# Expert-table gathers in turns of four rows instead of two

### What is the reference?

```python
def one(xb):                                   # 128 tokens
    q = (xb @ wq).reshape(PEER_BLOCK, PEER_HEADS, 2, PEER_HALF)
    s = jnp.einsum('thpd,hpnd->thpn', q, keys).astype(jnp.float32)
    s_top, i_top = lax.top_k(s, PEER_TOPK)
    ...                                        # idx: 16 experts per token and head
    g = jax.nn.softmax(best, axis=-1)
    ue = jnp.take(u_tab, idx, axis=0)
    ve = jnp.take(v_tab, idx, axis=0)
    act = jax.nn.gelu(jnp.einsum('td,thkd->thk', xb, ue).astype(jnp.float32), approximate=False)
    return jnp.einsum('thk,thkd->td', (g * act).astype(ve.dtype), ve)
```

### What was edited?

Each turn of a table is four rows long, and the wait in front of it asks for four free slots instead of two. The order of rows in a table, the slots, the number of gathers and everything on the other engines are as before.

```diff
-                    for s in range(0, TOPK, 2):
+                    for s in range(0, TOPK, 4):
                         if n < units:
                             if TOPK * n + s >= U_SLOTS:
-                                pool.wait_ge(u_used, TOPK * n + s + 2 - U_SLOTS)
+                                pool.wait_ge(u_used, TOPK * n + s + 4 - U_SLOTS)
                             pool.sem_inc(going, 1)
-                            for j in (s, s + 1):
+                            for j in range(s, s + 4):
                                 gather(u_row, u_in, T["peer_u"], n, j)
                         if n:
                             if TOPK * (n - 1) + s >= V_SLOTS:
-                                pool.wait_ge(v_used, TOPK * (n - 1) + s + 2 - V_SLOTS)
+                                pool.wait_ge(v_used, TOPK * (n - 1) + s + 4 - V_SLOTS)
                             pool.sem_inc(going, 1)
-                            for j in (s, s + 1):
+                            for j in range(s, s + 4):
                                 gather(v_row, v_in, T["peer_v"], n - 1, j)
```

### What does the profiler show before the change?

The page is one execution under the profiler, slowest core; times in us unless marked ns, Lnnn a source line. Parts: engine busy times, 40 slices in busy tenths (PEclk is TensorE's granted clock), DMA queues, the critical chain, the costliest instruction groups (busy, mean ns, idle before and its releaser), DMA issues. The chain is left out here.

```text
span 7726.5 us, 100218 instructions
## 1 busy us (share of the span) xinstructions
PE 5831.2 (75%) x37744; PEld 4138.3 (54%) x37744; DVE 4193.5 (54%) x8860; ACT 1922.6 (25%) x3652; POOL 2682.3 (35%) x2848
## 2 busy tenths in 40 slices
PE   4886778977567777878657768898775777888774
PEld 4765778856533333333256658897574333333331
DVE  2368223264476777777444572323635776767764
ACT  1345211132122222222114441112311222222221
POOL 0110000020067777777501100001101777777773
PEclk8998889978889999999979889998787999999998
DMA  5100111101599999999921102020025999999996
GB/s 214 35 32 12 66 66 65 57 0 47 213 356 407 405 403 405 407 401 408 350 84 35 38 27 77 33 88 34 3 98 220 408 408 404 404 404 402 406 407 265
DMA packets 467170, 1660.05 MB, mean 215 GB/s; under 512 B 48360, under 2 KB 113064, under 8 KB 455340
## 3 DMA queue, kind: packets, MB, share of 16 engines
q0 software_dynamic: 368640, 1342.34, 43.9%
q1 hardware_dynamic: 96622, 306.17, 10.6%
q10 hardware_dynamic: 1440, 5.24, 0.2%
HBM read 1638.71 MB, written 20.10 MB: 215 GB/s over the span
## 5 line engine op out<-in xcount | busy, mean ns | idle before, releaser
L1643 PE MATMUL ex_ps_y<-early,peer_small 128*128 128x512 f32 x5120 | 2372.2, 609 | 732.5 <-DMA early<-in_peer_v,ex_index 732.1
L1643 PEld LDWEIGHTS ex_ps_y<-early,peer_small 128*128 128x128 f32 x5120 | 937.7, 192 | 2086.3 <-DMA early<-in_peer_v,ex_index 1238.1
L1552 DVE CUSTOM_DVE_ANT_0 ring<-ring,ex_ps_h 128x1024 f32<-128x1024 f32 x1280 | 1519.1, 1220 | 812.3 <-DMA ring<-in_peer_u,ex_index 797.5
L1461 POOL DMA_INDIRECT ring<-in_peer_u,ex_index x1280 | 1220.0, 953 | 736.3 <-issue 293.7
L1461 POOL DMA_INDIRECT early<-in_peer_v,ex_index x1280 | 1225.2, 957 | 408.1 <-issue 375.8
L1603 ACT ACTIVATE peer_small<-ident,ex_w 128x128 f32<-128x128 f32 x1280 | 448.3, 393 | 934.7 <-PE ex_ps_y L1643 933.7
L845 POOL TENSOR_TENSOR rec_k<-rec_k,rec_bounds 128x256 f32<-128x256 f32 x80 | 69.2, 865 | 983.0 <-ACT rec_k L834 982.9
L473 POOL MEMSET conv_u<- 128x8 f32 x2 | 0.2, 112 | 1079.4 <-POOLq L79 1079.4
L639 POOL TENSOR_TENSOR att_qs<-att_q,ring 128x512 f32<-128x512 f32 x16 | 20.2, 1263 | 958.3 <-DMA att_lam_in<-in_lam 813.2
L107 DVE TENSOR_TENSOR mg_wl<-ring,mg_wh 128x2048 fp32r<-128x2048 f32 (+1 forms) x54 | 111.0, 2056 | 353.5 <-ACT mg_wh L211 353.2
L1596 ACT ACTIVATE ex_act<-ex_dot 128x16 f32<-128x16 f32 x80 | 17.2, 216 | 1124.6 <-DVE ex_dot L1552 1124.6
(11 more groups left out here) (330 smaller groups left out, 13233.2 us busy)
## 6 DMA issues: line engine op xcount, KB each, us to landing
ring<-in_w_in SPq DMA_DIRECT2D x36, 2048.0 KB, 12.4
ring<-in_mod_w SPq DMA_DIRECT2D x16, 2048.0 KB, 19.8
ring<-in_w_branch SPq DMA_DIRECT2D x12, 2048.0 KB, 8.2
early<-in_mod_w SPq DMA_DIRECT2D x12, 2048.0 KB, 20.4
ring<-in_w_in SPq DMA_DIRECT2D x40, 512.0 KB, 4.8
ring<-in_w_in SPq DMA_DIRECT2D x20, 1024.0 KB, 8.5
ring<-in_peer_u,ex_index POOLq DMA_INDIRECT x1280, 8.8
early<-in_peer_v,ex_index POOLq DMA_INDIRECT x1280, 9.0
```

What stands on the lines that cost most here:

```text
L1461: nc.gpsimd.indirect_dma_start(rows[slot], None, table, bass.IndirectOffsetOnAxis(ap=index[n % 4][:, s:s + 1], axis=0)).then_inc(arrived[s ...
L1552: V.tensor_tensor_reduce(out=row, in0=row, in1=ps_h[:], scale=1.0, scalar=0.0, op0=ALU.mult, op1=ALU.add, accum_out=dot[n % 2][:, s:s + 1] ...
L1643: last = nc.tensor.matmul(ps_y[n % 2][:, c:c + 512], diag[s % DIAGS], v_row[s % V_SLOTS][:, c:c + 512], start=s == 0, stop=s == TOPK - 1)
```

### How long did it take before?

| | before |
|---|---|
| median time | 7725.53 us (7724.11 to 7735.52, 3 runs) |
| profiled execution, its own time | 7728.35 us |
| its span | 7726.5 us |
| PE busy | 5831.2 us (75%) |
| DVE busy | 4193.5 us (54%) |
| POOL busy | 2682.3 us (35%) |
| gathers (queue q0) | 1342.34 MB, 368640 packets |

### Faster or slower?

About level: a run takes 0.31% more time than it did.

The kernel became slower by 0.3%. Median 7749.07 us (7742.55 to 7761.68, 10 runs) beside 7726.15 us before (7722.23 to 7735.52, 10 runs); the ratio is 1.0031, 95% interval 1.0021 to 1.0041. The profiled execution after took 7750.72 us with a span of 7748.9 us. The ratios leave out one run of the kernel before (17466.0 us) and one of the kernel with the query product moved (7889.24 us, at a granted clock of 0.78), which lie far from all others.

What follows compares the result with a forecast made beforehand. It took DMA transfers to bound the expert stages, with backlog enough for the 80 units to keep their time; only the stage ends lose, 2 us per layer, 4 us in sum, giving 7730 us, range 7712 to 7780 us.

Steps and rivals of the forecast that it cites:

- the transfers set the pace: Expert stages: DMA share 1.02 at 405 GB/s over 1,200 us, with GpSimd busy 877 us and VectorE 852 us.
- the longer wait behind the routing cancels against the shorter run of gathers: First table's loop: two more dot products, some 2.4 us, against 11 gather steps instead of 13, 2.5 us less.
- the second table may wait a microsecond or two for TensorE, which the same backlog covers: Units where the query product falls behind the second row: a second-table run waits 1 to 2 us, hidden by DMA backlog.
- 2 us per layer are lost at the ends: Ends of each stage, one table gathered alone: four-slot wait leaves four in flight, last product later; 4 us in sum.
- about a microsecond: End of each stage: the last product was to run about a microsecond later.
- The way to be wrong that it named: Backlog less even than its median, some engines dry behind the longer wait: 1 us per 80 units, 80 us, 7806 us.

### Why was the prediction right or wrong?

The prediction said 7730 us with a range of 7712 to 7780, most likely within 0.2% of before. The median was 7749.07 us, in the range, but 0.31% slower (0.21 to 0.41%). "Slower" had a chance of 0.27. The stated time was missed by about 19 us. That it lies in the range is in part luck: the upper half of the range was there for engines running dry behind the first table's wait, and the loss came from the second table's wait and from the ends.

**That the transfers set the pace: right.** In the middle of a stage the gathers move 405 GB/s before and 402 to 405 after. The 39 units of a layer between its first dot products and its last (from the end of unit 0's to the end of unit 39's) took 1628.7 and 1628.8 us before, 1634.1 and 1637.2 us after. These 13.8 us go with 16.0 us more in which DMA engines held no packet (24.0 us after, 8.0 us before; counted where fewer than 16 packets were under way, as a share of 16 engines). Idle engines are not the only way to lose, though: with waits of four in the old order of two some 43 us were lost there, and only 18 us more stood idle.

**That the longer wait behind the routing cancels against the shorter run of gathers: right, and shown.** The routing is the choice of the next experts, in which VectorE makes no dot products. The first gather behind it needs four dot products instead of two, but only 11 gathers follow up to the last row of the unit instead of 13. With both tables' waits lengthened in the old order of two, where nothing pays the first table's wait back, the kernel took 7767.19 us beside 7730.32 before, ratio 1.0050, and the median from a gather's issue to its landing fell from 8.9 to 6.9 us. With turns of four and the first table's longer wait, but the second table waiting in pairs, that median was 9.0 us and the 39 units of a layer took 1629.5 and 1627.9 us, beside 1628.7 and 1628.8 before. GpSimd's wait behind the routing was then 108 us, beside 114 before. In the changed kernel it is 67 us, which fits GpSimd now often standing in the other wait instead.

**That the second table may wait a microsecond or two for TensorE, which the same backlog covers: wrong, and this step is the main cause of the loss.** GpSimd waited 111.9 us for TensorE ahead of the second table instead of 26.1. Outside the last unit of each layer it did so 33 times ahead of row 8 (the ninth row of a unit, which opens its third turn), 2.2 us over the usual gap on average and up to 4.8 us in all. The backlog did cover the shorter waits; in the 12 units where the DMA ran dry, GpSimd had been idle 2.9 to 4.8 us, more than the "microsecond or two". With that table's waits alone put back to pairs the kernel took 7740.8 us (ratio 1.0013 instead of 1.0031); with only the query product moved behind the fourth row it took 7739.51 us (ratio 1.0012). In both the 39 units of a layer took 1627.6 to 1629.5 us, as before, and not 1634.1 and 1637.2. So some 12 to 14 of the 23 us are this wait.

Two things make the wait. The query product, mostly 5.9 to 6.3 us in the traces, stands behind the second row of a run whose four slots are now asked for as one. Before, row 8 asked for the first two rows alone, which are used ahead of the query product. And the granted clock of TensorE in the stages fell from 0.99 to 0.94 and 0.91, which the prediction didn't look at. It has two levels, 2.4 and 1.2 GHz. The rows of the second table now come in fours, and between two bursts TensorE mostly pauses 2.7 or 3.1 us, where it paused 1.4 us between two pairs. In the two stretches of 1,200 us, 46 of 168 bursts began at the lower level, and 7 of 355 before. Two rows that began so took 6.51 us instead of 3.70 in one of them. The first two rows of a unit with queries began low in 17 of 44 units and in none before, and all 12 units that ran dry are among the 17. The Trainium skill, in *TensorE: Matmul & The Clock Gate*, section "HAM oscillation — how this bites in real kernels", describes matmuls that start at the low clock each time because they waited for a DMA before. This trace agrees in kind, though only about every fourth burst began low: with pauses of 1.4 us the granted clock was 0.99, with pauses of 2.7 to 3.1 us it was 0.94 and 0.91.

Neither of the two did much harm to the middle alone. With the query product moved the clock stayed at 0.94 and the middle cost nothing. With the pauses filled by idle products the clock was 0.99 again, the query product stayed where it was, and the 39 units took 1628.4 and 1629.7 us. The low start was left in 6 units instead of 17. The filling shifts TensorE's work in other ways as well, so that the clock is the whole of its effect is likely and not shown; that kernel as a whole took 7758.64 us, in part because the filling also ran at the end, where it costs 8.6 us a layer.

**That 2 us per layer are lost at the ends: right in kind, too small.** It was 5.5 to 6.9 us a layer in the two kernels that lost nothing in the middle (second table in pairs, or query product moved), and 5.7 and 8.4 us in the changed one. At the start the first table is gathered alone; its ninth gather waits for four dot products:

```profile
2159.67 0.94 POOL L1461 DMA_INDIRECT ring<-in_peer_u,ex_index  x1 [5.78 <-DVE ex_dot L1552]
```

Before, the same wait was 3.50 us. The first unit so takes 33.0 us instead of 30.7. At the end, TensorE alone sets the time: behind the last dot product it has 20 rows to multiply instead of 18, as the last run of the unit before is four rows long (first before, then after; 4 matmuls for a row):

```profile
3806.93 31.17 PE L1643 MATMUL ex_ps_y<-early,peer_small 128*128 128x512 f32 x72 [1.42 <-DMA early<-in_peer_v,ex_index]
```

```profile
3809.74 34.60 PE L1643 MATMUL ex_ps_y<-early,peer_small 128*128 128x512 f32 x80 [3.11 <-DMA early<-in_peer_v,ex_index]
```

Two rows more at 1.7 us are 3.4 us; the prediction had "about a microsecond". In the second layer the same 80 matmuls took 37.58 us, some of them at the low clock. With the first and last turns put back to pairs, and the query product moved, the kernel took 7727.76 us beside 7725.89 (ratio 1.0002, 0.9993 to 1.0011). By the medians the loss went from 22.9 us to 9.2 with the query product moved, and to 1.9, which is not told from zero, with the ends in pairs too: some 14 us in the middle, some 7 to 9 at the ends. The traces, one execution each, show 11 to 14 us at the ends; the difference stays open.

**The way to be wrong that it named**, a backlog too thin behind the longer wait, was the right place in kind: engines ran dry. But it was behind the second table's wait, in 12 of 78 units, and not behind the routing in each.

### What carries over to other kernels?

When a wait for several slots is made one, look up what the consumer does between the first and the last of them: other work that stands within the group now delays all of its slots, and moving it to the group's border cost the middle nothing here. Longer turns also turn short pauses of TensorE into long ones; price the next burst at the clock that it will be granted, and count the rows that stand behind the last turn, as the end of a stage has no backlog to hide them.

### What did the runs show of the hardware?

The granted clock fell without any change in TensorE's work: the same 5,120 matmuls kept it busy 2372.2 us before and 2485.0 us after, at 0.99 and at 0.94 and 0.91 in the middle of the stages, as pauses grew from 1.4 to 2.7 or 3.1 us. In the middle of a stage this cost nothing by itself: with the second table waiting in pairs the same matmuls were busy 2484.6 us, and the 39 units took 1629.5 and 1627.9 us, as before. At the end of a stage, where TensorE alone sets the time, it can: the last 80 matmuls took 37.58 us in one layer and 34.60 us in the other.

A DMA share of 1.02 does not say that the DMA lost nothing: it reads 1.02 at 405 GB/s, and also at the 400 and 399 GB/s of the kernel with waits of four in the order of two. GpSimd's count of instructions in the stretch, nearly all gathers, tells more: 917 before, 905 there in the second layer.
